# Recurrent mixer of a two-model stack: projections two pairs ahead, gate functions for four blocks at once, 1 - a^2 without a reciprocal

## The diff under test

The mixer's order of work changes on all engines. The u projections run two pairs ahead, and the weights of the two block gates of a pair come as one unit. The convolution reads u from PSUM instead of a padded copy in SBUF. Exp, tanh and square root are done for four blocks at once, in buffers of four blocks. 1 - a^2 is formed as (1 + a^2) * tanh, with a^2 from a Square on ScalarE and one VectorE operation; the reciprocal and the addition before it go. The statistics of the memory stand behind the second pair's convolution. The scan's result is written where the product stood.

```diff
@@ -58,6 +58,10 @@
+LRU_ORDER = [("u", 0), ("u", 1), ("u", 2), ("ai", 0), ("u", 3), ("ai", 1), ("g", 0), ("ai", 2), ("g", 1), ("ai", 3),
+             ("g", 2), ("g", 3)]
+
+
...
@@ -174,13 +178,12 @@
     down("fox", T["ab_w_out"][0], 8)
     cross(0)
     ffn("f0", T["w_ffn_gu"][0], T["w_ffn_gu"][0], DFF, T["w_ffn_down"][0])
-    for n in range(-1, 4):
-        if n < 3:
-            cols(("lru", "u", n + 1), T["c_w_in"][0], 1280 + 256 * n, 256)
-        if n >= 0:
-            for name, w in (("a", "c_w_a"), ("i", "c_w_i")):
-                units.append((("lru", name, n), T[w][0, n].rearrange("(k p) n -> p k n", p=128), 128, 2, 256))
-            cols(("lru", "g", n), T["c_w_in"][0], 256 * n, 256)
+    for name, n in LRU_ORDER:
+        if name == "ai":
+            both = [T[w][0, n].rearrange("(k p) n -> p k n", p=128) for w in ("c_w_a", "c_w_i")]
+            units.append((("lru", "ai", n), both, 128, 4, 256))
+        else:
+            cols(("lru", name, n), T["c_w_in"][0], (1024 if name == "u" else 0) + 256 * n, 256)
     down("lru", T["c_w_out"][0], 8)
     cross(1)
     ffn("f1", T["w_ffn_gu"][1], T["w_ffn_gu"][1], DFF, T["w_ffn_down"][1])
@@ -267,13 +270,11 @@
         X_ON = BIG[:, 8192:10240].rearrange("p (a n) -> p a n", a=2)
         L_Y = BIG[:, 0:4096].rearrange("p (k n) -> p k n", k=NK)
-        L_US = BIG[:, 4096:5126].rearrange("p (j n) -> p j n", j=2)
-        L_UC = BIG[:, 5126:7174].rearrange("p (q j n) -> p q j n", q=2, j=2)
-        L_RG = BIG[:, 7174:8198].rearrange("p (j n) -> p j n", j=2)
-        L_IG = BIG[:, 8198:9222].rearrange("p (j n) -> p j n", j=2)
-        L_AG = BIG[:, 9222:10246].rearrange("p (j n) -> p j n", j=2)
-        L_GE = XN[:, 0, :].rearrange("p (j n) -> p j n", j=2)
-        L_TM = XN[:, 1, :].rearrange("p (j n) -> p j n", j=2)
+        L_UC = BIG[:, 4096:7168].rearrange("p (q j n) -> p q j n", q=3, j=2)
+        L_RG = BIG[:, 7168:9216].rearrange("p (i n) -> p i n", i=4)
+        L_AG = BIG[:, 9216:11264].rearrange("p (i n) -> p i n", i=4)
+        L_TM = XN[:, :, :].rearrange("p a (b n) -> p (a b) n", b=2)
+        L_GE = L_TM
         L_UR = RB[:, :].rearrange("p (q s j n) -> p q s j n", q=2, s=2, j=2)
         L_CW = VC[:, 28:60].rearrange("p (j i) -> p j i", j=4)
         L_CB, L_BA, L_BI = VC[:, 60:68], VC[:, 68:76], VC[:, 76:84]
@@ -368,12 +369,14 @@
             sp.dma_start(CST[:, :], T["consts"]).then_inc(consts_in.sem, consts_in.up("consts"))
             for t in range(NT):
                 sp.dma_start(X[:, t, :], T["x"][0, tcol(t), :]).then_inc(x_in[t].sem, x_in[t].up("x"))
-            for n, (_, src, p, k, w) in enumerate(units):
+            for n, (_, srcs, p, k, w) in enumerate(units):
                 if n >= NSTG:
                     g.wait_ge(*ac.at("hi", n - NSTG))
                     g.wait_ge(*ve.at("lo", n - NSTG))
-                dst = STG[0:p, n % NSTG, 0:k * w].rearrange("p (k n) -> p k n", k=k)
-                sp.dma_start(dst, src).then_inc(landed[n % NSTG].sem, landed[n % NSTG].up("unit", n))
+                dst = STG[0:p, n % NSTG, 0:k * w].rearrange("p (z k n) -> p z k n", z=len(srcs), k=k // len(srcs))
+                for z, src in enumerate(srcs):
+                    sp.dma_start(dst[:, z], src).then_inc(landed[n % NSTG].sem, landed[n % NSTG].up())
+                landed[n % NSTG].name("unit", n)
             for t in range(NT):
                 g.wait_ge(*ve.at("f5", "x", t))
             sp.dma_start(out[0].rearrange("(t p) n -> p t n", p=128), X[:, :, :]).then_inc(stored.sem, stored.up("out"))
@@ -706,34 +709,25 @@
             def lru():
                 first_feats([("lru", "u", 0), ("lru", "u", 1)], "f0", [("lru", "u", i) for i in range(4)],
-                            [(ac, ("lru", "us", i)) for i in range(4)])
-                for n in range(4):
-                    if 0 < n < 3:
-                        w = take(("lru", "u", n + 1))
+                            [(ve, ("lru", "uc", i)) for i in range(4)])
+                for name, n in LRU_ORDER[2:]:
+                    w = take(("lru", name, n))
+                    if name == "ai":
+                        g.wait_ge(*ve.at("lru", "ur", 2 * n + 1))
+                        op = lambda k: (L_UR[:, n % 2, 0, k, :], L_UR[:, n % 2, 1, k, :])
                         for j in range(2):
-                            i = 2 * n + 2 + j
-                            b = where["lru", "u", i] = pick(ALL, (ac, ("lru", "us", i)))
-                            feat(w, 128 * j, 128, b, ("lru", "u", i))
-                        drop(("lru", "u", n + 1))
-                    wa, wi = take(("lru", "a", n)), take(("lru", "i", n))
-                    g.wait_ge(*ve.at("lru", "ur", 2 * n + 1))
-                    op = lambda k: (L_UR[:, n % 2, 0, k, :], L_UR[:, n % 2, 1, k, :])
-                    for j in range(2):
-                        i = 2 * n + j
-                        b = where["lru", "a", i] = pick(ALL, (ac, ("lru", "rg", i)))
-                        feat(wa, 128 * j, 128, b, ("lru", "a", i), rhs=op, nk=2)
-                        b = where["lru", "i", i] = pick(ALL, (ac, ("lru", "i", i)))
-                        feat(wi, 128 * j, 128, b, ("lru", "i", i), rhs=op, nk=2)
-                    drop(("lru", "a", n))
-                    drop(("lru", "i", n))
-                    if n == 3:
+                            i = 2 * n + j
+                            for gate, point, k0 in (("a", "rg", 0), ("i", "i", 2)):
+                                b = where["lru", gate, i] = pick(ALL, (ac, ("lru", point, i)))
+                                feat([z[:, k0:k0 + 2] for z in w], 128 * j, 128, b, ("lru", gate, i), rhs=op, nk=2)
+                    else:
+                        for j in range(2):
+                            i = 2 * n + j
+                            b = where["lru", name, i] = pick(ALL, (ac, ("lru", "g", i)) if name == "g" else (ve, ("lru", "uc", i)))
+                            feat(w, 128 * j, 128, b, ("lru", name, i))
+                    drop(("lru", name, n))
+                    if (name, n) == ("ai", 3):
                         memory_turn(1)
-                    w = take(("lru", "g", n))
-                    for j in range(2):
-                        i = 2 * n + j
-                        b = where["lru", "g", i] = pick(ALL, (ac, ("lru", "g", i)))
-                        feat(w, 128 * j, 128, b, ("lru", "g", i))
-                    drop(("lru", "g", n))
                 out_proj("lru", 8, ht_operand, lambda k: ve.at("lru", "ys", k), plain=True)
             def nsa(l, prev):
@@ -1152,75 +1146,99 @@
                 turn("f0", 3)
                 after(("f0", "d", 20))
-                def inputs(n):
-                    q = n % 2
+                def first_tap(n):
                     for j in range(2):
                         i = 2 * n + j
                         g.wait_ge(*mm.at("lru", "u", i))
-                        if n:
-                            g.wait_ge(*ve.at("lru", "uc", i - 2))
-                        else:
-                            g.wait_ge(*ve.at("lru", "zero"))
-                        a.copy(L_US[:, j, 3:515], P[:, where["lru", "u", i], :]).then_inc(ac.sem, ac.up("lru", "us", i))
-                        g.wait_ge(*ac.now())
-                        if n >= 2:
-                            g.wait_ge(*ve.at("lru", "iu", 2 * (n - 2) + 1))
-                        fn(L_UC[:, q, j, :], L_US[:, j, 3:515], ACT.Identity, "lru", "uc", i, scale=L_CW[:, 3, i:i + 1],
-                           bias=L_CB[:, i:i + 1])
+                        if n == 3:
+                            g.wait_ge(*ve.at("lru", "iu", 1))
+                        fn(L_UC[:, n % 3, j, :], P[:, where["lru", "u", i], :], ACT.Identity, "lru", "uc", i,
+                           scale=L_CW[:, 3, i:i + 1], bias=L_CB[:, i:i + 1])
+
+                def rounded(n):
+                    for j in range(2):
+                        i = 2 * n + j
                         g.wait_ge(*ve.at("lru", "uc", i))
                         if n >= 2:
                             g.wait_ge(*mm.at("lru", "i", 2 * (n - 2) + 1))
-                        a.copy(L_UR[:, q, 0, j, :], L_UC[:, q, j, :]).then_inc(ac.sem, ac.up("lru", "ur", i))
-                    after(("lru", "u", n))
+                        a.copy(L_UR[:, n % 2, 0, j, :], L_UC[:, n % 3, j, :]).then_inc(ac.sem, ac.up("lru", "ur", i))
                 def gates(n):
-                    after(("lru", "a", n))
-                    after(("lru", "i", n))
                     for j in range(2):
                         i = 2 * n + j
                         g.wait_ge(*mm.at("lru", "a", i))
-                        if n:
-                            g.wait_ge(*ve.at("lru", "y", i - 2))
-                        fn(L_RG[:, j, :], P[:, where["lru", "a", i], :], ACT.Sigmoid, "lru", "rg", i, bias=L_BA[:, i:i + 1])
+                        if n >= 2:
+                            g.wait_ge(*ve.at("lru", "h", i - 4))
```

(210 more changed lines are left out.)

## The program it belongs to

```python
def rglru_mixer(h, w_in, conv_w, conv_b, w_a, b_a, w_i, b_i, lam, w_out):
    gate, u = jnp.split(h @ w_in, 2, axis=-1)
    u = causal_depthwise_conv(u, conv_w) + conv_b          # 4 taps
    ub = u.reshape(bsz, seq, LRU_BLOCKS, LRU_BW)           # 4 blocks of 256
    r = jax.nn.sigmoid(einsum("bsnc,ncd->bsnd", ub, w_a) + b_a)
    i = jax.nn.sigmoid(einsum("bsnc,ncd->bsnd", ub, w_i) + b_i)
    log_a = -RG_C * r * jax.nn.softplus(-lam)
    a = jnp.exp(log_a)
    b = jnp.sqrt(-jnp.expm1(2.0 * log_a)) * (i * u)
    _, hs = lax.associative_scan(_lru_combine, (a, b), axis=1)   # h_t = a_t h_(t-1) + b_t
    y = jax.nn.gelu(gate) * hs
    return y @ w_out
```

## Where the time went without the edit

| | before |
|---|---|
| median of 3 runs | 3818.21 us (3815.76 to 3835.15) |
| profiled execution, its own time | 3815.4 us |
| its span | 3813.6 us |
| PE busy (matmuls) | 3614.4 us, 95% |
| DVE busy | 1500.3 us, 39% |
| ACT busy | 1240.3 us, 33% |
| mean granted TensorE clock | 0.962 of full speed |

### Profiler output for the unedited kernel

The page is one execution under the profiler, slowest core; times in us unless marked ns, Lnnn a source line. Parts: engine busy times, 40 slices in busy tenths (PEclk is TensorE's granted clock), DMA queues, the critical chain, the costliest instruction groups (busy, mean ns, idle before and its releaser), DMA issues.

```text
span 3813.6 us, 40267 instructions
## 1 busy us (share of the span) xinstructions
PE 3614.4 (95%) x17809; PEld 3045.2 (80%) x17809; DVE 1500.3 (39%) x1654; ACT 1240.3 (33%) x1797; POOL 16.0 (0%) x33
## 2 busy tenths in 40 slices
PE   6998999998798999999999999999999999999998
PEld 6777788887587888888888877888888888778886
DVE  3534342336843323332235454233333344543233
ACT  2334232225743322232224243222322233432222
POOL 0000000000000000000000000000000000000000
PEclk9979999999899999999999799999999998899999
DMA  4303123221232232233222201322232223013321
GB/s 129 122 23 122 65 91 100 93 89 64 97 111 78 76 101 94 100 100 100 95 94 81 84 1 56 110 95 94 89 111 97 92 62 114 11 34 111 100 100 44
DMA packets 241982, 326.45 MB, mean 86 GB/s; under 512 B 19360, under 2 KB 210944, under 8 KB 241808
## 3 DMA queue, kind: packets, MB, share of 16 engines
q1 hardware_dynamic: 235984, 308.77, 24.7%
q0 software_dynamic: 4064, 14.71, 1.2%
q10 hardware_dynamic: 1760, 0.40, 0.1%
HBM read 321.74 MB, written 2.10 MB: 85 GB/s over the span
## 4 chain that ended last, share of the span: by engine, by line
PE 86%; DVE 8%; ACT 5%; issue 1%; ACTq 0%; DVEq 0%
PE P L447 26%; PE P L448 25%; PE P L449 25%; PE P L568 3%; PE P L547 3%; PE P L452 2%; DVE HT L1351 2%; ACT XN L908 1%; DVE BIG L1351 1%; ACT WR L901 1%; DVE X L1351 1%; ACT BIG L908 1%; DVE WR L1343 1%; DVE BIG L1360 1%; DVE BIG L1696 1%; DVE XN L1360 1%
## 5 line engine op out<-in xcount | busy, mean ns | idle before, releaser
L1343 DVE TENSOR_TENSOR WR<-STG,WR 128x2048 fp32r<-128x2048 f32 (+4 forms) x303 | 668.9, 2211 | 1456.3 <-ACT WR L901 1456.2
L447 PE MATMUL P<-HT,WR 128*128 128x512 f32 (+1 forms) x3080 | 1153.2, 374 | 77.0 <-DVE HT L1351 39.2
L448 PE MATMUL P<-HT,WR 128*128 128x512 f32 (+1 forms) x3080 | 1148.2, 373 | 0.0
L449 PE MATMUL P<-HT,WR 128*128 128x512 f32 (+1 forms) x3080 | 1147.4, 373 | 0.0
L901 ACT CAST WR<-STG 128x2048 fp32r<-128x2048 f32 (+4 forms) x303 | 556.4, 1843 | 1181.3 <-PE P L449 1181.2
L447 PEld LDWEIGHTS P<-HT,WR 128*128 128x128 f32 x3080 | 596.6, 194 | 180.6 <-DVE HT L1351 43.8
L449 PEld LDWEIGHTS P<-HT,WR 128*128 128x128 f32 x3080 | 596.1, 194 | 97.1
L448 PEld LDWEIGHTS P<-HT,WR 128*128 128x128 f32 x3080 | 596.8, 194 | 95.7
L447 PE MATMUL P<-WR,HT 128*128 128x512 f32 (+1 forms) x1344 | 523.8, 390 | 16.1 <-DVE HT L1351 16.1
L448 PE MATMUL P<-WR,HT 128*128 128x512 f32 (+1 forms) x1344 | 521.9, 388 | 0.0
L449 PE MATMUL P<-WR,HT 128*128 128x512 f32 (+1 forms) x1344 | 521.8, 388 | 0.0
(11 more groups left out here) (157 smaller groups left out, 2601.4 us busy)
## 6 DMA issues: line engine op xcount, KB each, us to landing
STG<-in_w_ffn_gu_dram SPq DMA_DIRECT2D x44, 1024.0 KB, 5.1
STG<-in_ffn_w_gate_dram SPq DMA_DIRECT2D x44, 1024.0 KB, 5.1
STG<-in_ffn_w_up_dram SPq DMA_DIRECT2D x44, 1024.0 KB, 5.1
STG<-in_ffn_w_down_dram SPq DMA_DIRECT2D x44, 1024.0 KB, 4.9
STG<-in_w_ffn_down_dram SPq DMA_DIRECT2D x22, 1024.0 KB, 4.8
STG<-in_w_xkv_dram SPq DMA_DIRECT2D x16, 1024.0 KB, 5.3
STG<-in_ab_w_in_dram SPq DMA_DIRECT2D x12, 1024.0 KB, 5.5
STG<-in_w_in_dram SPq DMA_DIRECT2D x12, 1024.0 KB, 5.2
```

The source lines that it names most:

```text
L447: pe.matmul(o, lh, rh, start=first, stop=False)
L448: pe.matmul(o, lh, rl, start=False, stop=False)
L449: return pe.matmul(o, ll, rh, start=False, stop=last)
L1343: v.tensor_tensor(WR[0:p, n % NWR, 1, cut], STG[0:p, n % NSTG, cut], WR[0:p, n % NWR, 0, cut].bitcast(F32), ALU.subtract).then_inc(ve.sem, ...
```

## Measured

The edit saved 1.1% of the run time.

| | before | after |
|---|---|---|
| median | 3818.21 us (3806.93 to 3839.66, 9 runs) | 3777.19 us (3757.82 to 3796.47, 9 runs) |
| profiled execution, its own time | 3815.4 us | 3794.83 us |
| its span | 3813.6 us | 3793.0 us |
| the mixer's stage in it | 877.86 to 1044.97 us: 167.1 us | 901.41 to 1031.27 us: 129.9 us |
| DVE busy, whole span | 1500.3 us | 1469.9 us |

The changed kernel takes 0.9891 of the time before (0.9857 to 0.9924), some 41 us less; the forecast was 21 us less, and its range ended at 3784 us.

What follows compares the result with a forecast made beforehand. The prediction took the alternation of VectorE and ScalarE, not TensorE, to bound the stretch before the mixer's output projection. 31.6 - 4.9 - 6 gave about 21 us off the path, hence 3797 us, range 3784 to 3810.

Steps and rivals of the forecast that it cites:

- TensorE was not the limit there: Ahead of the mixer's output projection: 110 us of matmuls in 167 us, so some 57 us are waiting and low clock.
- the time taken off VectorE and ScalarE, 31.6 us: Mixer: reciprocals 26.8 us, additions 3.4 us and table loads 6.4 us go, squares add about 5.0 us; 31.6 us off the path.
- the forecast's way to a slower kernel: Mixer: batches of four hold banks and weight casts, TensorE stands twice some 13 us, lower clock; about 3826 us; slower had 0.04.
- the new order itself costs about 6 us in bank waits and an early memory statistic: Mixer: gate projections' banks come free only after a decay of four, memory statistics stand early on ScalarE; about 6 us lost.
- gave 10.9 us back to the new order: Mixer: the two losses subtracted, 4.9 us for the last decay of four blocks and about 6 us for new waits.
- The bank wait feared: Mixer's gate projections: their banks come free only after a decay of four; part of the about 6 us of waits.
- a burden on ScalarE: Mixer: memory statistics standing early on ScalarE, counted within the about 6 us of waits that the new order makes.
- about five table loads go, 6.4 us: ScalarE in the mixer: about five fewer table loads from the order of functions, 6.4 us at 1283 ns each.
- the last decay, now of four blocks, gives back 4.9 us before the output projection: Between last gates and output projection: two more scans (2.4 us) and four exponentials and tanhs (2.5 us), a loss of 4.9 us.

## Looking back

### Why the prediction was wrong in size and right in direction

The kernel became 41 us faster (3818.21 to 3777.19 us, ratio 0.9891, 0.9857 to 0.9924) where 21 us were forecast. **The main cause is that the mixer's stage (from the first matmul of the u projections to the first of the output projection) fell from 167.1 to 129.9 us, mostly because TensorE's waits in it fell from 38.2 to 9.8 us, and it takes two parts of the change together to do that: the reciprocals out of VectorE, and an order in which TensorE has weights and projections to work on meanwhile.** With only the reciprocal taken out of the old order the stage lost 12.7 us; with everything but that it lost 13.4 us; with both 37.2 us, so 11.1 us are of neither alone.

*That TensorE was not the limit there, and how much slack it had: right.* The forecast set 110 us of matmul work at an undisturbed pace against 167 us (the stretch it took the pace from had a granted clock of 0.98; at the 90 in 20 us of the changed kernel it is 107 us). After the change the stage is 130 us, so there was room.

*That the time taken off VectorE and ScalarE, 31.6 us, would come off the path one for one: wrong as put.* In the old order, 30.2 us less of VectorE made the stage only 12.7 us shorter. While ScalarE and VectorE went through reciprocal and square root, TensorE had a gate projection to do. It then stood for other things: five waits, 20.5 us in all, were for the low part of weights that VectorE had yet to form, two of them before the first reciprocal, and taking the reciprocal out left the longest of the five and the one at the second pair nearly as they were (6.17 and 3.64 us became 6.13 and 3.24 us). So it did the wait at the last pair (4.27 us became 4.19 us), for a bank that a sigmoid behind three weight casts on ScalarE had to free. In the new order the same eight reciprocals cost 23.9 us, since they come as two batches of 13.4 us with little to run beside them: with them put back TensorE waited 15.4 us and 17.2 us. That is also the forecast's way to a slower kernel, TensorE standing twice for a whole decay of some 13 us: it came only with the reciprocals in the new order. A term of a sum was priced without its order; in one order it is worth about half of what it is in the other.

*That the new order itself costs about 6 us in bank waits and an early memory statistic: this is the step that failed, and it had the wrong sign.* The order was booked as a cost with no gain of its own. Everything but the reciprocal is worth 13.4 us alone and 24.5 us (154.4 to 129.9 us) once the reciprocal is gone. Undone singly in the changed kernel, its parts cost 7.7 us (u projections one pair ahead, not two), 7.2 us (memory statistics back behind the first decay) and 6.5 us (the two gates' weights as two units). The two errors pulled against each other: the forecast took 31.6 us of work off and gave 10.9 us back to the new order, while removing the reciprocal and then changing the order gained 12.7 and 24.5 us. That 21 us lies as near to the measured gain as it does is in part luck. The bank wait feared does exist, but it is 3.5 us, in a single place: the matmuls of the last gates take the bank of the first gate projection, which its gelu frees. The profile ends the wait with a VectorE product, and that gelu on ScalarE ends at the same moment (994.8 us); with the statistics put back behind the first decay the profile names the gelu.

The memory statistics were the plainest misreading. They were taken as a burden on ScalarE; in the new place they run while TensorE has projections to do. In the old place each logarithm and exponential needs a table load, as the timeline of before shows:

```profile
972.43 1.28 ACT L908 ACT_TABLE_LOAD   x1
973.72 0.29 ACT L908 ACTIVATE STAT<-STAT,EPSC 128x1 f32<-128x1 f32 x1
974.03 1.28 ACT L908 ACT_TABLE_LOAD   x1
975.33 0.20 ACT L908 ACTIVATE STAT<-STAT 128x1 f32<-128x1 f32 x1
```

In the changed kernel they stand behind the norm of the layer before, with no sigmoid in between, and need none:

```profile
942.71 0.29 ACT L902 ACTIVATE STAT<-STAT,EPSC 128x1 f32<-128x1 f32 x1
943.03 0.20 ACT L902 ACTIVATE STAT<-STAT 128x1 f32<-128x1 f32 x1
```

*That about five table loads go, 6.4 us: mis-sized, and of little weight.* Eleven went (20 to 9, 14.1 us of ScalarE at 1283 ns). But what a load costs depends on whether TensorE waits for ScalarE there: with the decay done in batches of two there were four more loads and the stage was 1.0 us longer, with the memory statistics in their old place there were also four more, and it was 7.2 us longer. The Trainium skill, ScalarE: Activation LUTs, "Table sets: the hidden batching unit", puts tanh into the set of exp. The trace agrees: four exponentials and four tanhs follow each other without a load, from 973.35 to 977.6 us.

```profile
973.35 2.19 ACT L902 ACTIVATE BIG<-BIG 128x512 f32<-128x512 f32 x4
975.45 2.18 ACT L902 ACTIVATE XN<-BIG 128x512 f32<-128x512 f32 x4
```

*That the last decay, now of four blocks, gives back 4.9 us before the output projection: not borne out.* The wait ahead of the output projection fell from 11.57 to 4.40 us, and with batches of two it was 5.63 us, no shorter.

*The range of 3784 to 3810 us was too narrow on the fast side* for a sum whose largest open term, what the order gives, had been set to a loss.

What stays open: the convolution's reading u from PSUM without the SBUF copy was not run alone, and the three parts of the order may overlap as the reciprocal and the order do, so 7.7, 7.2 and 6.5 us are not to be added up. In the whole time, 41 us against 37.2 us in the stage is within the interval (29 to 55 us from the ratio's); nothing outside the stage was shown to gain, as the time behind it varies by 17 us among the eight profiled kernels. The parts undone singly rest on one profile each. The chances had 0.60 on faster by over 0.5%, which is what came (1.1%).

### What to carry to other kernels

Before pricing an operation taken off an engine, list the waits of the engine that sets the pace one by one with what ended each: an operation is worth its time only in those that end behind it, and where they end in weight preparation, look at the order and the slots. If a change takes work away and also reorders, price the old work in both orders; the reciprocals here were worth 12.7 us in the old and 23.9 us in the new. And place small chores where their engine is idle and its tables are already loaded: the same memory statistics were 7.2 us cheaper at the earlier place.

### What the runs showed of the hardware that was not expected

What a wait cost TensorE in clock did not grow with its length. After the 3.47 us wait of the changed kernel the first matmul and twelve more ran at the lower of its two clocks (1.2 instead of 2.4 GHz; the granted clock was 0.51 from 995.0 to 1000.8 us, then 1.00); behind the 15.4 us wait, with the reciprocals put back, it was the first and eight more (0.52 from 1007.5 to 1011.6 us, then 1.00):

```profile
994.92 0.77 PE P L450
995.69 0.43 PE P L451
...
1000.38 0.42 PE P L450
```

At 0.23 us a matmul the thirteen from 994.92 us to 1000.80 us would take 3.0 us instead of 5.9 us; the nine behind the long wait 2.1 us instead of 4.2 us.

All eight profiled kernels have such a stretch at the start of the stage and one behind the 1.9 us wait that follows. Beyond these, the kernel before has five inside the stage, and its stage less its waits is 128.9 us. With only the reciprocal taken out it has four, and 126.9 us. In the new order there are two with the u projections one pair ahead, 120.8 us, and one in the other five kernels, 119.3 to 120.2 us, though the sum of their waits goes from 9.8 to 34.5 us. Not every wait had such a stretch behind it: after the 1.75 us wait of the kernel before the granted clock was 1.00 (909.8 to 912.0 us), and so it was after one of 1.46 us with the gates' weights as two units (925 to 929 us).

A change of table cost what the row of the load says and no more: the squares end at about 979.7 us, the load stands from 979.74 us for 1.28 us, and the square roots start at 981.03 us. The Trainium skill, ScalarE: Activation LUTs, "What ACT_TABLE_LOAD costs", gives 1283 ns for the load and 2.66 us for every switch with a drain. The first figure agrees with the row; the drain of 1.38 us is not seen here, and the measurement decides.

```profile
977.54 2.18 ACT L902 ACTIVATE BIG<-BIG 128x512 f32<-128x512 f32 x4
979.74 1.28 ACT L902 ACT_TABLE_LOAD   x1
981.03 2.20 ACT L902 ACTIVATE BIG<-BIG 128x512 f32<-128x512 f32 x4
```

The lower clock in the unchanged attention layer lasts differently from one execution to the next: of the eight profiled kernels, five start the mixer at 876.5 to 878.3 us, two at 901.4 to 902.0 us and one at 866.8 us. A gain of 1% in this program cannot be read from one execution's time, but it can be read from the length of a stage.
